# Second block: scores that alternate between two PSUM banks, weight products between turn and scores, token means between column products

**Profile.** One profiled execution on the slowest core, in us unless ns is written; L12 is line 12 of the kernel. 1 busy time (PEld: TensorE's weight loads), 2 busy tenths in 40 slices (PEclk: granted clock), 3 DMA queues, 4 the chain that ended last, 5 costly groups with the idle time before them and its releaser, 6 DMA issues.

```text
span 2366.2 us, 33661 instructions
## 1 busy us (share of the span) xinstructions
PE 2336.2 (99%) x14460; PEld 2087.8 (88%) x14460; DVE 1795.2 (76%) x1833; ACT 1371.1 (58%) x1354; POOL 119.2 (5%) x94
## 2 busy tenths in 40 slices
PE   9999999999999999999999999999999999999999
PEld 8989999788878888888888888888889999889999
DVE  6856656766788888888888888887777676767766
ACT  5445445364567777777677767776555444645342
POOL 2001000001100000000000000000310001301000
PEclk9999999999999999999999999999999999999999
DMA  8645465463599999999999999998334555433553
GB/s 272 198 139 176 146 222 170 150 198 107 169 357 340 350 354 350 350 356 344 355 351 346 370 333 367 344 350 278 116 107 140 195 189 170 125 118 114 180 177 108
DMA packets 309786, 566.89 MB, mean 240 GB/s; under 512 B 12482, under 2 KB 137697, under 8 KB 309504
## 3 DMA queue, kind: packets, MB, share of 16 engines
q1 hardware_dynamic: 304848, 559.34, 67.9%
q10 hardware_dynamic: 4784, 5.35, 0.7%
HBM read 563.60 MB, written 1.05 MB: 239 GB/s over the span
## 4 chain that ended last, share of the span: by engine, by line
PE 86%; DVE 6%; DMA 4%; ACT 3%; issue 0%; POOL 0%; ACTq 0%; SPq 0%; DVEq 0%; POOLq 0%
PE bank L1041 21%; PE bank L823 15%; PE bank L1059 11%; PE bank L665 9%; PE bank L807 7%; PE bank L653 6%; PE bank L253 6%; DVE wL L205 3%; DMA raw<-in_od_moe_gu 3%; PE bank L675 3%; ACT wH L234 2%; PE bank L1392 2%; PE bank L639 2%; PE bank L1340 2%; DMA raw<-in_od_moe_down 1%; DVE arena L205 1%
## 5 line engine op out<-in xcount | busy, mean ns | idle before, releaser
L205 DVE TENSOR_TENSOR wL<-raw,wH 128x2048 fp32r<-128x2048 f32 (+4 forms) x550 | 1214.2, 2217 | 341.8 <-ACT wH L234 339.4
L234 ACT ACTIVATE wH<-raw 128x2048 fp32r<-128x2048 f32 (+4 forms) x550 | 1015.4, 1849 | 490.7 <-PE bank L823 104.9
L1041 PE MATMUL bank<-wH,ra 128*128 128x512 f32 x1792 | 577.5, 393 | 4.4 <-DVE wL L205 4.1
L1041 PEld LDWEIGHTS bank<-wH,ra 128*128 128x128 f32 x1792 | 336.5, 188 | 76.4 <-issue 5.5
L823 PE MATMUL bank<-ra,wH 128*128 128x256 f32 x2112 | 382.4, 283 | 2.7 <-DVE arena L226 2.7
L1041 PE MATMUL bank<-wL,ra 128*128 128x512 f32 x896 | 348.7, 389 | 0.0
L823 PEld LDWEIGHTS bank<-ra,wH 128*128 128x128 f32 x2112 | 329.5, 192 | 4.5 <-DVE arena L226 3.5
L823 PE MATMUL bank<-ra,wL 128*128 128x256 f32 x1056 | 298.8, 283 | 0.0
L1059 PE MATMUL bank<-wH,ra 128*128 128x512 f32 x896 | 287.3, 392 | 0.2
L665 PE MATMUL bank<-wH,ra 128*128 128x512 f32 (+2 forms) x800 | 220.7, 358 | 0.5 <-DVE ra L208 0.5
L823 PEld LDWEIGHTS bank<-ra,wL 128*128 128x128 f32 x1056 | 202.7, 192 | 0.0
(11 more groups left out here) (214 smaller groups left out, 2589.2 us busy)
## 6 DMA issues: line engine op xcount, KB each, us to landing
raw<-in_od_moe_gu SPq DMA_DIRECT2D x224, 1024.0 KB, 6.5
raw<-in_od_moe_down SPq DMA_DIRECT2D x112, 1024.0 KB, 6.6
raw<-in_ev_ffn_gu SPq DMA_DIRECT2D x22, 1024.0 KB, 5.1
raw<-in_ffn_w_gate SPq DMA_DIRECT2D x22, 1024.0 KB, 5.4
raw<-in_ffn_w_up SPq DMA_DIRECT2D x22, 1024.0 KB, 5.4
raw<-in_ffn_w_down SPq DMA_DIRECT2D x22, 1024.0 KB, 4.9
raw<-in_xa_wkv SPq DMA_DIRECT2D x16, 1024.0 KB, 5.3
raw<-in_od_pw_w SPq DMA_DIRECT2D x12, 1024.0 KB, 5.0
```

The lines of the kernel that those rows point to most:

```text
L205: self.op.tensor_tensor(out, a, b, op).then_inc(*self.sig.up(name))
L234: self.op.activation(out, a, ACT.Copy, **kw).then_inc(*self.sig.up(name))
L1041: m = p.op.matmul(out[:, :], a, b, start=half == 0 and c == 0 and i == 0, stop=half == 1 and c == 3 and i == 2)
```

**Starting point.**

| | before |
|---|---|
| median of 3 runs | 2374.26 us (2366.45 to 2377.89) |
| profiled execution, its own time | 2368.06 us |
| its span | 2366.2 us |
| TensorE busy | 2336.2 us (99%) |
| VectorE busy | 1795.2 us (76%) |
| ScalarE busy | 1371.1 us (58%) |
| chain that ended last | PE 86%, DVE 6%, DMA 4%, ACT 3% |
| mean granted TensorE clock | 0.995 |

**Reference program.**

```python
def _rms_norm(x, g): ...            # x / sqrt(mean(x*x)) * g

for l in range(2):                                   # second block, two layers
    xn = _rms_norm(x, attn_norm[l])
    h = xn @ w_in[l]                                 # the column products, 1024 x 2916
    cq, ckv, kr, fox_qkv, fox_f, moba_qkv, diff_qkv, mem_q = jnp.split(h, split_at, axis=-1)
    # five groups of heads (mla, fox, moba, diff, mem), each:
    #   scores = q @ k^T (fox adds a decay, all but mem a causal mask),
    #   p = softmax(scores * scale), o = p @ v
    mixed = jnp.concatenate([o_a, o_b, o_c, o_d, o_e], axis=-1)
    x = x + mixed @ w_o[l]                           # the out products, 1280 x 1024
    xn = _rms_norm(x, ffn_norm[l])
    gate = _causal_dwconv(xn @ ffn_w_gate[l], ffn_conv_w[l], ffn_conv_b[l])
    x = x + (jax.nn.silu(gate) * (xn @ ffn_w_up[l])) @ ffn_w_down[l]
```

**Patch.** Three things. In the scores of a quad, matmuls go to the two banks in turn, the decay terms of fox come after all products of queries and keys, and the masks of both banks come last. Of a weight product that stood behind the scores of a quad, a half (for columns, one of the two halves of the tokens) now stands ahead of them, behind the turn of the quad before. And in layer 0 the 32 small matmuls of the two token means go between the column products of the second mla half, four after each, where they had followed them.

```diff
-    def pe_tm_half(self, p, s, tag, half, wd, outs, x, x_ready, by_chunk=False):
+    def pe_tm_half(self, p, s, tag, half, wd, outs, x, x_ready, by_chunk=False, ts=(0, 1), between=None):
 
         wh, wl = self.pe_block(p, tag, 4)
-        for t, c in ([(t, c) for c in range(4) for t in range(2)] if by_chunk else [(t, c) for t in range(2) for c in range(4)]):
-            ts = slice(t * 128, (t + 1) * 128)
+        for t, c in ([(t, c) for c in range(4) for t in ts] if by_chunk else [(t, c) for t in ts for c in range(4)]):
+            at = slice(t * 128, (t + 1) * 128)
...
+            if between:
+                between(t, c)
...
         columns("mla", 0)
-        columns("mla", 1)
         if l:
+            columns("mla", 1)
             self.pe_token_mean(p, (s, "w"), self.wsq)
         else:
-            self.pe_two_means(p, s)
+            columns("mla", 1, (0, 1), self.pe_two_means(p, s))
...
         score(0)
         columns("diff_v", 0)
         turn(0)
+        columns("diff_v", 1, first)
         score(1)
-        columns("diff_v", 1)
+        columns("diff_v", 1, other)
         value(0)
         turn(1)
+        columns("moba_qk", 0, first)
         score(2)
-        columns("moba_qk", 0)
+        columns("moba_qk", 0, other)
         value(1)
         turn(2)
...
         value(6)
         turn(7)
+        product("mla", 0, 8)
         score(8)
-        product("mla")
+        product("mla", 8, 16)
         value(7)
         turn(8)
+        product("fox", 0, 8)
         score(9)
         self.pe_qk_turn(p, s, l, "mem")
-        product("fox", 0, 8)
+        product("fox", 8, 12)
         self.pe_out_turn(p, s, "diff", 7)
-        product("fox", 8, 16)
+        product("fox", 12, 16)
         value(8)
         turn(9)
+        product("diff", 0, 4)
         score(10)
-        product("diff", 0, 8)
+        product("diff", 4, 8)
         value(9)
         turn(10)
+        product("diff", 8, 12)
         score(11)
-        product("diff", 8, 16)
+        product("diff", 12, 16)
...
-        for c in range(C):
-            p.wait_ge(*self.act.of(((s, "w"), "sq", c // 2)))
-            for t in range(2):
-                m = p.op.matmul(b[:, 2 * t:2 * t + 2], self.wsq[:, c, t * 128:(t + 1) * 128], self.wm[:, c, :],
-                                start=c == 0 and t == 0, stop=c == C - 1, skip_group_check=True)
-        m.then_inc(*self.pe.up((s, "w")))
+
+        def chunk(t, c):
+            n = 2 * c + t
+            p.wait_ge(*self.act.of(((s, "w"), "sq", n // 2)))
+            for half in range(2):
+                m = p.op.matmul(b[:, 2 * half:2 * half + 2], self.wsq[:, n, half * 128:(half + 1) * 128], self.wm[:, n, :],
+                                start=n == 0 and half == 0, stop=n == C - 1, skip_group_check=True)
+            if n == C - 1:
+                m.then_inc(*self.pe.up((s, "w")))
+        return chunk
...
-        for b in range(2):
-            out = self.bank(p, (s, "S", n, b), self.act, (s, "exp", n, 2 * b + 1))[:, 0:2 * q.nk].rearrange("p (m k) -> p m k", m=2)
-            first = True
+        outs = [self.bank(p, (s, "S", n, b), self.act, (s, "exp", n, 2 * b + 1))[:, 0:2 * q.nk].rearrange("p (m k) -> p m k", m=2)
+                for b in range(2)]
+        last = len(q.qk[0]) - 1
+        for j in range(last + 1):
             for m in range(2):
-                for one, other in q.qk[2 * b + m]:
-                    i = p.op.matmul(out[:, m, :], one, other, start=first, stop=False, skip_group_check=True)
-                    first = False
-            if q.masked:
-                i = p.op.matmul(out[:, :, q.nk - 128:q.nk], self.ident_r[:, :],
-                                self.mask_r[:, :].unsqueeze(1).broadcast_to([128, 2, 128]),
-                                start=False, stop=True, skip_group_check=True)
-            i.then_inc(*self.pe.up((s, "S", n, b)))
+                for b, out in enumerate(outs):
+                    one, other = q.qk[2 * b + m][j]
+                    i = p.op.matmul(out[:, m, :], one, other, start=j == 0 and m == 0, stop=False, skip_group_check=True)
+                    if not q.masked and j == last and m:
+                        i.then_inc(*self.pe.up((s, "S", n, b)))
+        if q.masked:
+            for b, out in enumerate(outs):
+                p.op.matmul(out[:, :, q.nk - 128:q.nk], self.ident_r[:, :],
+                            self.mask_r[:, :].unsqueeze(1).broadcast_to([128, 2, 128]),
+                            start=False, stop=True, skip_group_check=True).then_inc(*self.pe.up((s, "S", n, b)))
```

More of the change, by code:

```diff
@@ L655, in pe_fm_block @@
             m.then_inc(*self.pe.up(*done))
-    def pe_tm_half(self, p, s, tag, half, wd, outs, x, x_ready, by_chunk=False):
+    def pe_tm_half(self, p, s, tag, half, wd, outs, x, x_ready, by_chunk=False, ts=(0, 1), between=None):
         wh, wl = self.pe_block(p, tag, 4)
-        for t, c in ([(t, c) for c in range(4) for t in range(2)] if by_chunk else [(t, c) for t in range(2) for c in range(4)]):
-            ts = slice(t * 128, (t + 1) * 128)
+        for t, c in ([(t, c) for c in range(4) for t in ts] if by_chunk else [(t, c) for t in ts for c in range(4)]):
+            at = slice(t * 128, (t + 1) * 128)
             p.wait_ge(*x_ready(4 * half + c))
-            xh, xl = x[0][:, 4 * half + c, ts], x[1][:, 4 * half + c, ts]
+            xh, xl = x[0][:, 4 * half + c, at], x[1][:, 4 * half + c, at]
             for i, (a, b) in enumerate(passes(xh, xl, wh[:, c], wl[:, c])):
@@ L1163, in pe_second, with columns @@
         x_ready = lambda c: (self.dve.of((s, "x_lo", c)))
-        def columns(k, half):
+        def columns(k, half, ts=(0, 1), between=None):
             p.span = (0, 4)
-            if half == 0:
+            if half == 0 and 0 in ts:
                 for t in range(2):
@@ L1170, in columns @@
             outs = [self.ps(("in", l, k, t)) for t in range(2)]
-            self.pe_tm_half(p, ("in", l, k), ("in", l, k, half), half, W_IN[k][1], outs, self.X8, x_ready, k == "mla")
+            self.pe_tm_half(p, ("in", l, k), ("in", l, k, half), half, W_IN[k][1], outs, self.X8, x_ready, k == "mla", ts, between)
             p.span = (4, 8)
@@ L1176, in pe_second @@
         product = lambda *k: self.pe_out_product(p, s, l, *k)
+        first, other = (0,), (1,)
         p.span = (4, 8)
@@ L1200, in pe_second @@
         turn(0)
+        columns("diff_v", 1, first)
         score(1)
-        columns("diff_v", 1)
+        columns("diff_v", 1, other)
         value(0)
         turn(1)
+        columns("moba_qk", 0, first)
         score(2)
-        columns("moba_qk", 0)
+        columns("moba_qk", 0, other)
         value(1)
         turn(2)
+        columns("moba_qk", 1, first)
         score(3)
         self.pe_qk_turn(p, s, l, "diff")
-        columns("moba_qk", 1)
+        columns("moba_qk", 1, other)
         value(2)
         turn(3)
+        columns("moba_v", 0, first)
         score(4)
+        columns("moba_v", 0, other)
         self.pe_out_turn(p, s, "mla", 1)
-        columns("moba_v", 0)
         value(3)
         turn(4)
+        columns("moba_v", 1, first)
         score(5)
@@ L1221, in pe_second @@
             self.pe_spread(p, "s0")
-        columns("moba_v", 1)
+        columns("moba_v", 1, other)
         value(4)
         turn(5)
+        columns("mem_q", 0, first)
         score(6)
         self.pe_out_turn(p, s, "fox", 3)
-        columns("mem_q", 0)
+        columns("mem_q", 0, other)
         value(5)
         turn(6)
+        columns("mem_q", 1, first)
         score(7)
-        columns("mem_q", 1)
+        columns("mem_q", 1, other)
         self.pe_qk_turn(p, s, l, "moba")
```

**Predicted.** TensorE was taken to bound the kernel, busy for 2336 of 2366 us. Scores 20 us, less 7 us of new waits, plus 2 us from the token means gave 15 us: predicted 2360 us, range 2349 to 2371 us.

**Outcome.** New time over old: 0.9954, so close to no change.

| | before | after |
|---|---|---|
| median | 2374.36 us (2366.45 to 2377.89, 4 runs) | 2359.89 us (2359.11 to 2362.99, 4 runs) |
| ratio | 1 | 0.9954, 95% interval 0.9936 to 0.9972 |
| span of the profiled execution | 2366.2 us | 2357.3 us |
| TensorE busy | 2336.2 us | 2317.6 us |
| mean granted TensorE clock | 0.995 | 0.997 |

The kernel is faster by 0.46%: 10.9 us by the ratio, 14.5 us by the two medians, 8.9 us by the two spans. The page of after: busy time of each engine, then the chain that ended last.

The account below looks back on a forecast made before the run.

Parts of the forecast that it names:

- score term: Attention scores, both layers: with masks last the two banks run at once, saving 10 us per layer, 20 us in all.
- far rival: Nine turns per layer lose the full half product, alternating row groups do not overlap: about 2390 us; slower by over 0.5%: 0.05.
- term for new waits: Attention, both layers: half a weight product covers the exponentials less, about 3.5 us of new waits per layer, 7 us in all.
- The token means: Layer 0: TensorE is slow for some 3 us after them; spread between column products they should give back 2 us.

**Why the prediction was right, and where it missed.**

The main cause of the measured gain is that the score products of the two banks now run at the same time on different rows of the array, because no 128-row matmul (mask or decay) stands between them any more. Put into the kernel before by itself, this change of the scores brought it to 0.9956 of its time, as good as the whole change (0.9954); everything else of the change, with the old scores, gave 1.001. With both banks moved onto the same rows the eight instructions of a wide quad took 1.92 us instead of 1.07 us, and the attention stage of both layers did 13.4 us more work at full clock.

*The size of the score term* (20 us for both layers, from the unmasked memory quad, which already ran its two banks together) was right: steps from start to start fell from 25.6 to 15.8 us in the second layer, and the kernel with new scores alone did 18.9 us less work at full clock in both layers. The wide quad (256 keys) was forecast at 1.07 us plus 0.35 us and took 1.06 us plus 0.35 us. Only mla, on 96 rows, forecast to gain 0.2 us per layer, gained nothing (1.13 us became 1.20 us, 1.97 us stayed). The Trainium skill, "TensorE: Matmul & The Clock Gate", section "Part 3: Packing small matmuls — row/col tiling", has this mechanism: matmuls with a short contraction, placed on different row groups, run in the array at the same time. The traces agree: 1.07 us on different rows, 1.92 us on the same. The Trainium skill, "TensorEngine Tiling (Array Packing)", section "Key Properties", adds that a change of tiling mode drains the engine. The traces agree in so far as a mask on all rows between the two banks made them take 2.66 us and not 1.41 us.

*The bank-to-bank alternation* was not told apart from the place of the masks in the prediction, whose far rival still rested on it. It is worth nothing: with the products of bank 0 all ahead of those of bank 1 and the masks still last, the ratio was 0.9949 and the quad took 1.07 us.

*The term for new waits* (7 us for both layers, because only half of a weight product is left to cover the exponentials) had about the right size by luck, with the wrong cause. Idle time of TensorE rose by 8.6 us. But in the second layer the waits for exponentials rose only from 0.9 to 2.1 us, where 3.5 us of new ones had been forecast (in both layers by 2.1 us, forecast 7 us), and of the five quads named only quads 1, 5 and 6 waited for them, not 10 and 11. The rest waits for VectorE: 2.0 us in front of the scores of quad 7 (one of the wide diff quads), for a bank whose emptying stands behind a weight split of 2.28 us, 1.1 us for the results of diff, 0.6 us in two smaller places. The kernel with new scores and the old order, whose cover was whole, had 10.5 us of idle time where the kernel before had 3.1 us; the new order with the old scores had 6.8 us. So the larger part of the waits comes with the new scores themselves, for two reasons. They are shorter, so TensorE reaches the places that wait for VectorE earlier. And their code takes both banks ahead of the first product: in front of quad 7 the new order waited 0.8 us with the old scores, after the products of the first bank had run, and 2.0 us with the new ones, ahead of all. Both reasons are read from code and timelines; no kernel with VectorE's order changed, or with the second bank taken later, was run.

*What the prediction left out* is the price of splitting the weight products, whose halves now meet the short matmuls at more seams: with the old scores the new order did 2.8 us more work at full clock than before, and with the new scores 3.1 us more than the new scores alone. In the second layer the passes of the weight products took 2.0 to 2.2 us more once they stood in 30 pieces instead of 19.

*The token means* (32 matmuls of two columns, in one run before and now four after each column product; 2 us forecast) gave back 1.6 us: the 24 passes behind them took 5.55 us instead of 7.18 us. After 3.6 us of 32 matmuls of two columns the granted clock before was 0.53 and 0.62 in the next two slices of 2 us, that is mostly 1.2 GHz; after, it was 1.00 there, 2.4 GHz. The means themselves became no cheaper. But the kernel lost more time at half clock than the stretch behind the means, and more of it came back: by the granted clock of all runs about 13 us were lost in the kernel before, and 7 to 9 us in the three kernels with the new order and the spread means. Which of the two brings the part beyond the 1.6 us was not separated.

Summed from the two traces of the whole change: 19 us less for the scores, 3 us more for the seams, 8.6 us more idle, 3.5 us less at half clock, together 10.8 us. The forecast of 15 us was 4 us too high against this and against the ratio (10.9 us, by its interval 7 to 15 us): the scores gave 1 us less than forecast, the waits took 1.6 us more, the seams took 3 us for which there was no term, and 1.5 us more came back from half clock. A gain of over 0.5%, held the likeliest at 0.56, is left open by a measured 0.46% (0.28% to 0.64%). That the predicted 2360 us met the measured 2359.89 us so closely is luck: it was counted down from a median of 2374.26 us, where 20 later runs of the same kernel had 2368.82 us.

*The far rival* (every turn waits with its full half product lost and the row groups do not overlap) was put at 2390 us. Its own figures, 1.5 to 2.8 us nine times in each of two layers, make 27 to 50 us, so at least 2399 us with the 2 us of the means given back.

My expectation that the new scores in the old order would be faster than the whole change, since nothing of their cover was lost, also fell: 0.9956 against 0.9954. That kernel had 3.1 us less work and 1.2 us less idle time in its stage, but 11.9 us lost at half clock against 3.4 us in the profiled executions, and about 15 us against 7 us in the whole kernel by the granted clock of all runs (0.993 to 0.995 in eight, 0.996 to 0.998 in four). Those two were timed on different occasions. The fairer comparison is with the changed kernel whose products go bank after bank, timed beside the new scores alone: 2356.28 us (2354.54 to 2357.85, 7 runs) against 2358.78 us (2355.05 to 2365.65, 8 runs). So the new order with the spread means seems worth some 2.5 us besides the new scores: its extra work and waits cost less than what it saves at half clock. The two ranges overlap, so this is likely and not shown.

**What to carry to other kernels.**

Where matmuls use 32 or 64 rows of the array, put those on different rows next to each other and keep every 128-row matmul (a mask, a bias, a decay term) out of the run; their order within the run did not matter here. A quad of the same kernel without masks, which already took half, gave the size of the gain to a few hundredths of a microsecond; look for such a case in the trace before writing the change. And when TensorE is busy 99% of the time, ask of every microsecond saved which engine is next in line: here waits for VectorE, busy only 69% of this stage, and for the exponentials of ScalarE took back 8.6 of 19 us. Where the products of two banks are joined into one run, the first product waits for both banks; see which of them comes free last. And look at the granted clock of all runs beside the time: here it told two kernels of nearly the same time apart.

**What the runs showed of the hardware that was not expected.**

TensorE ran the two row groups at once although the program has all four instructions of the first row group ahead of all four of the second (in the kernel with products bank after bank and masks last): 1.07 us for the eight, where eight on the same rows took 1.92 us, with four weight loads in each 0.1 us slice from the second one on, where the masked quad of before had one or two. The Trainium skill, "TensorE: Matmul & The Clock Gate", section "Part 3: Packing small matmuls — row/col tiling", says that matmuls start and end strictly in program order. By that rule the second row group could not have started before the last instruction of the first had started, and the eight would have taken clearly longer than the 1.06 us of the alternating order; the measurement decides.

The loss at half clock is as large as the effects under study, and only in part chance. In the first layer of single traces it was 0 us with the products bank after bank, 1.7 us in the changed kernel and 8.5 us in the kernel with the new scores alone, whose 128-key fox quad therefore took 1.15 us instead of 0.64 us for its eight 64-row instructions. Over all runs the granted clock was 0.993 to 0.995 with the new scores alone and 0.996 to 0.998 in the changed kernel, though TensorE waited for less time in the first of the two.
